# First sequence: bias tables loaded in two column halves, modulation chunks ten and eleven loaded later

## What was changed

It acts in the first sequence alone. The table of each of heads four to seven is loaded in two halves of its columns: the first when the buffer's old head has ended, the second when GpSimd has done its multiplication of the head before and the first half has landed. The first score group of a head waits for both. Chunk ten is asked for after the near keys of the second head pair have been copied and the near values of that pair have landed, and eleven after the multiplication of the second pair, ahead of w_ab. Their products move on TensorE: ten from behind head 1 to behind head 2, eleven from behind head 3 to behind head 5, and their transposes to behind heads 4 and 6. GpSimd's third multiplication of branch a also waits for product eleven.

```diff
--- before.py
+++ after.py
@@ -177,9 +177,10 @@
               ("qk", 1): [("modT", 4), ("modT", 5), ("mod", 6), ("mod", 7)],
               ("v", 1): [("modT", 6), ("modT", 7), ("mod", 8), ("mod", 9)],
               ("head", 1, 0): [("modT", 8), ("modT", 9)],
-              ("head", 1, 1): [("mod", 10)],
-              ("head", 1, 3): [("modT", 10), ("mod", 11)],
-              ("head", 1, 4): [("modT", 11)]}
+              ("head", 1, 2): [("mod", 10)],
+              ("head", 1, 4): [("modT", 10)],
+              ("head", 1, 5): [("mod", 11)],
+              ("head", 1, 6): [("modT", 11)]}
 LATE_AT = {4: 40960, 5: 57344, 6: 57344, 7: 49152, 8: 57344, 9: 49152, 10: 57344, 11: 57344}
 
 
@@ -496,7 +497,9 @@
 
     def table_loaded(s, h):
 
-        return (s_tab, s_tabc)[s == 0][h % 4], 16 * (max(s - 1, 0) * 2 + h // 4 + 1)
+        if s == 0:
+            return s_tabc[h % 4], 16 if h < 4 else 48
+        return s_tab[h % 4], 16 * ((s - 1) * 2 + h // 4 + 1)
 
     def sums_of(h):
 
@@ -1488,9 +1491,13 @@
             if s == 0 and h < 4:
 
                 pool.wait_ge(s_pv, group_index(0, 0, (h + 1) * NG[0]))
-                pool.dma_start(out=tabs[h][:], in_=G_d.ap()[h + 4]).then_inc(s_tabc[h], 16)
+                pool.dma_start(out=tabs[h][:, 0:NTB // 2], in_=G_d.ap()[h + 4][:, 0:NTB // 2]).then_inc(s_tabc[h], 16)
             if h:
                 pool_att_b(pool, s, h - 1)
+            if s == 0 and h < 4:
+
+                pool.wait_ge(s_tabc[h], 32)
+                pool.dma_start(out=tabs[h][:, NTB // 2:NTB], in_=G_d.ap()[h + 4][:, NTB // 2:NTB]).then_inc(s_tabc[h], 16)
         pool_att_b(pool, s, 7)
 
     def pool_att_b(pool, s, h):
@@ -1534,16 +1541,17 @@
         pool_k_mid(pool, s, 0)
         pool_k_near(pool, s, 0)
         pool_k_mid(pool, s, 1)
-        if s == 0:
-            pool_late(pool, 10)
         for hp in range(1, 4):
             pool_k_near(pool, s, hp)
             if s == 0 and hp == 1:
-                pool_late(pool, 11)
+                pool.wait_ge(s_va[1], 16)
+                pool_late(pool, 10)
             if hp < 3:
                 pool_k_mid(pool, s, hp + 1)
             pool_att_a(pool, s, hp - 1)
             if hp == 2:
+                if s == 0:
+                    pool_late(pool, 11)
 
                 pool.dma_start(out=wab[:], in_=wab_d.ap()).then_inc(s_wab, 16)
         pool.wait_ge(s_pv, group_index(s, 1, 6 * NG[1]))
@@ -1552,6 +1560,8 @@
 
     def pool_att_a(pool, s, hp):
 
+        if s == 0 and hp == 2:
+            pool.wait_ge(*full(("mod", 11)))
         pool.wait_ge(s_rdena, 2 * (s * 4 + hp + 1))
         pool.tensor_tensor(out=att[1][:, hp * S + 1024:hp * S + 2048], in0=num[hp % 2][:, 1024:2048], in1=den[:, 1024:2048], op=ALU.mult).then_inc(s_attf, 1)
 
```

## The computation

```
mod = silu(c) @ w_ada + b_ada            # 1024 x 6144, in 12 chunks of 512
sh1, sc1, gt1, sh2, sc2, gt2 = split(mod, 6)
h = rms_norm(x) * (1 + sc1) + sh1
q, k, v, gates = h @ w_in                # branch a: 8 heads, branch b: 8 heads
yb = neighbourhood_attention(qb, kb, vb) # scores + bias table of the head
ya = dilated_mixture_attention(qa, ka, va)   # far, middle and near keys
merged = sig(ga) * (ya @ w_branch_a) + sig(gb) * (yb @ w_branch_b)
x = x + gt1 * rms_norm(merged @ w_out)
h = rms_norm(x) * (1 + sc2) + sh2
x = x + gt2 * rms_norm(conv_ffn(h))
```

## Baseline

| what | value |
|---|---|
| time, median of 3 runs | 3243.11 us (3239.39 to 3246.2) |
| the profiled execution | 3236.59 us |
| its span on the core shown (the slowest) | 3234.8 us |
| TensorE busy | 3094.6 us, 96% |
| mean granted TensorE clock | 0.991 |
| modulation chunks 4 to 11, issue to landing | 9.3 least, 13.1 median, 21.7 us most |
| tables, GpSimd queue, issue to landing | 7.7 least, 16.2 median, 34.4 us most |
| TensorE's wait for the near values, second sequence | 1.2 us |

### Profiler output for the unedited kernel

One profiled execution on the slowest core, in us unless ns is written; L12 is line 12 of the kernel. 1 busy time (PEld: TensorE's weight loads), 2 busy tenths in 40 slices (PEclk: granted clock), 3 DMA queues, 4 the chain that ended last, 5 costly groups with the idle time before them and its releaser, 6 DMA issues.

```text
span 3234.8 us, 52968 instructions; the slowest of 8 cores (3212.2 to 3234.8 us)
## 1 busy us (share of the span) xinstructions
PE 3094.6 (96%) x18692; PEld 1603.1 (50%) x18692; DVE 1856.3 (57%) x2480; ACT 1416.9 (44%) x1922; POOL 790.7 (24%) x552
## 2 busy tenths in 40 slices
PE   4989899999999999999999999999999999999998
PEld 2454774444444445486444444444648544444443
DVE  3423465677775543356567877563335666777732
ACT  4353563344443326465344444332637433544511
POOL 2232220023441022331013333102332101333300
PEclk9999999999999999999999999999999999999999
DMA  9747464342645883447233331686444634242142
GB/s 209 147 95 144 101 123 119 93 103 41 118 83 125 202 219 80 92 117 154 84 106 84 66 65 27 163 218 166 100 108 103 144 88 106 61 91 36 25 129 104
DMA packets 239678, 359.20 MB, mean 111 GB/s; under 512 B 165168, under 2 KB 177968, under 8 KB 233392
## 3 DMA queue, kind: packets, MB, share of 16 engines
q1 hardware_dynamic: 211248, 228.13, 26.2%
q0 software_dynamic: 26768, 121.39, 21.7%
q10 hardware_dynamic: 1408, 6.30, 0.6%
HBM read 383.36 MB, written 75.83 MB: 142 GB/s over the span
## 4 chain that ended last, share of the span: by engine, by line
PE 81%; DMA 9%; DVE 4%; issue 2%; ACT 2%; SPq 1%; POOL 1%; ACTq 0%; DVEq 0%; POOLq 0%
PE ps L807 27%; PE ps L648 10%; PE ps L777 10%; PE ps L845 8%; PE ps L770 5%; PE ps L753 5%; PE ps L677 4%; PE ps L707 4%; PE ps L679 4%; DMA x_next<-x 2%; PE ps L609 2%; DMA stat<-sums 1%; DMA v_rows<-v_rows_b 1%; DMA w_v_b<-w_qkv 1%; DMA y<-x 1%
## 5 line engine op out<-in xcount | busy, mean ns | idle before, releaser
L807 PE MATMUL ps<-hT,w_up 128*128 128x512 bf16 x4224 | 918.0, 380 | 12.0 <-DVE t_val L1374 8.2
L807 PEld LDWEIGHTS ps<-hT,w_up 128*128 128x128 bf16 x4224 | 413.2, 98 | 511.4 <-issue 18.7
L1374 DVE SCALAR_TENSOR_TENSOR t_val<-ps,spt,t_val 128x384 f32<-128x384 f32 (+3 forms) x528 | 359.8, 744 | 174.6 <-ACT t_val L1052 167.6
L950 ACT ACTIVATE exp<-ps 128x1024 bf16<-128x1024 f32 (+7 forms) x432 | 382.3, 888 | 159.0 <-PE ps L679 139.5
L1430 POOL TENSOR_TENSOR gT<-t_gate,t_val 128x1024 bf16<-128x1024 f32 x132 | 308.4, 2352 | 431.6 <-DVE t_gate L1374 398.8
L845 PE MATMUL ps<-w_down,gT 128*128 128x512 bf16 x1824 | 394.3, 379 | 5.7 <-DMA w_down<-w_down 4.7
L1374 DVE SCALAR_TENSOR_TENSOR t_gate<-ps,spt,t_gate 128x384 f32<-128x384 f32 (+3 forms) x528 | 359.6, 744 | 27.3 <-ACT t_gate L1052 20.5
L777 PE MATMUL ps<-hT,w_gate 128*128 128x512 bf16 x1536 | 346.2, 379 | 0.0
L648 PE MATMUL ps<-hT,w_qk 128*128 128x512 bf16 x1536 | 333.2, 379 | 4.5 <-DVE v_rows_b L1196 4.5
L845 PEld LDWEIGHTS ps<-w_down,gT 128*128 128x128 bf16 x1824 | 178.2, 98 | 221.8 <-issue 7.5
L1052 ACT ACTIVATE t_gate<-ps,spt 128x1024 f32<-128x1024 f32 x132 | 158.5, 1205 | 217.4 <-POOL gT L1430 174.4
(11 more groups left out here) (197 smaller groups left out, 3699.7 us busy)
## 6 DMA issues: line engine op xcount, KB each, us to landing
w_up<-w_up POOLq DMA_DIRECT2D x66, 512.0 KB, 5.4
x_merge<-x SPq DMA_DIRECT2D x48, 512.0 KB, 5.1
x<-x_merge SPq DMA_DIRECT2D x48, 512.0 KB, 2.7
x<-x SPq DMA_DIRECT2D x48, 512.0 KB, 3.3
y<-x SPq DMA_DIRECT2D x48, 512.0 KB, 4.4
x_next<-x SPq DMA_DIRECT2D x32, 512.0 KB, 5.0
w_qk<-w_qkv POOLq DMA_DIRECT2D x48, 256.0 KB, 5.7
rden<-rden_rows SPq DMA_DIRECT2D x24, 512.0 KB, 5.2
```

The costliest lines, as they stand in the source:

```text
L807: i = pe.matmul(bank(4 * half + tcn), lhsT=wup[u % 3][:, half * 1024 + k * 128:half * 1024 + k * 128 + 128], rhs=hT[:, k * S + tcn * 512:k ...
L950: act.activation(out=tap(expb[p % NEXP], 1024, 0, [(512, 2), (1, cols)]), in_=bankap(b, 0, [(512, 2), (1, cols)]), func=AF.Exp, scale=0.12 ...
L1374: return dve.scalar_tensor_tensor(out=t[:, lo:hi], in0=bank(b, src, hi - lo), scalar=w, in1=t[:, lo:hi], op0=ALU.mult, op1=ALU.add)
```

## Expected

TensorE was taken to set the pace in the first sequence's two attention stages, with only short waits to win; -3 -3 -1 +1.3 +1.2 = -4.5 us gave 3238.6 us, range 3231 to 3246.

## On the chip

The kernel needs nearly the same time, 0.25% less.

The kernel after takes 3236.3 us (median of 21 runs) against 3243.11 us before. The ratio is 0.9975, with a 95% interval of 0.9968 to 0.9982: 0.25% faster, some 8 us.

What follows compares the result with a forecast made beforehand.

Steps and rivals of the forecast that it cites:

- within 0.2%: Whole kernel: time within 0.2% of the kernel before, chance 0.52; faster by over 0.2% had 0.36, slower by over 0.2% 0.12.
- both places of the gain: First sequence's two attention stages: 3 us of accumulator-bank waits in the first, 3 us plus 1 us for clock in the second.
- 3 us for the wait: Second attention stage: 3 us saved of TensorE's 4.88 us wait for the last near gather, by asking for chunk ten later.
- 1 for the lower clock after it: Second attention stage: 1 us saved for the lower TensorE clock that follows the pause at the last near gather.
- 3 of the 8.0 us of waits for accumulator banks: First attention stage, first eight heads: 3 us saved of TensorE's six waits for banks VectorE frees, held up by sum gathers.
- loads that land late: Second attention stage: chunks ten and eleven land about on time for their products, 1.2 us of stalls together.
- one more place where a product interrupts the scores: Second attention stage: one more modulation product breaks into the score pipeline, costing 1.3 us by the wait and copy around it.
- The feared slow side: Both chunks land at 17 to 21 us, TensorE idles some 6 us at each, clock falls, halves give nothing: +7, 3250 us.
- -3 -3 -1 +1.3 +1.2: In us: first-stage bank waits, second-stage near-gather wait, lower clock after it, one more product place, stalls for chunks ten and eleven.

## Looking back

### Why the prediction was right, and which of its terms were not

The prediction was 4.5 us faster, 3238.6 us, with 3231 to 3246 as its range; 3236.3 us lies inside, but so would have been no change at all, 3243.1. Its likeliest class, "within 0.2%", had 0.52, and the kernel came out 0.25% faster (ratio 0.9975, 0.9968 to 0.9982), which had 0.36; the interval reaches from 0.18 to 0.32%, across the border of the two classes. The direction and both places of the gain were right; three sizes and one mechanism were not, and that the time still fell inside the range is in part luck: the gain by stretches was 11.5 us instead of 7, the cost 3.8 instead of 2.5, and the two errors offset each other in part.

**The main cause.** In the kernel before, the 1 MB load of modulation chunk ten ran while the value rows were stored and gathered for branch a, and its removal from there is the largest part of the gain. TensorE's wait for the near values fell from 5.1 us to nothing (mean of eight cores), and the stretch from the request of chunk eight to the second near copy from 72.7 to 64.7 us. With that one request put back to where the kernel before has it, and all else left as in the kernel after, the stretch was 71.9 us and the wait 4.5 us. With the chunks' part of the change alone it was 64.5, with the table halves alone 72.5. The load held up the two value-row stores ahead of the last quarter of the gather: 11.1 us from quarter to quarter with it, 6.3 without, and 10.7 to 12.4 against 5.5 to 6.5 us over the cores of the kernels before and after. The Trainium skill, page "DMA: Bandwidth & Descriptors", section "Issuing engines are not separate DMA queues", says that transfers begun by different engines run on the same 16 DMA engines and interleave; this case's traces agree, as SyncE's two stores, from quarter to quarter of the gather, took 4.9 us longer with a GpSimd load in flight.

**The wait and the clock behind it were mis-sized.** The prediction had 3 us for the wait, leaving some 2 of it, and 1 for the lower clock after it. From 36 us behind the request of chunk eight to the second near copy, TensorE's idle time fell from 9.2 to 4.0 us, and the granted clock rose from a mean of 0.869 over 36.7 us to 0.954 over 28.7 us (1 is the 2.4 GHz level; what lies below is time spent at 1.2 GHz). Length times what the clock lacks is 4.8 us before and 1.4 after. So the terms are 5.2 for idle time and about 3.4 for the clock; they overlap a little, as the stretch shrank by 8.0. In the kernel before, TensorE stood still for 5 us and its clock then fell: on core 3 it took up work at 346.73 us, and ran at 0.50 of full clock until 352 (window, length, busy us of PE, PEld, DVE, ACT and POOL, granted clock, DMA share, GB/s):

```profile
346.70:352.00 5.30, 5.27 (x59) 4.77 (x60) 0.00 (x0) 1.02 (x1) 0.00 (x0) 0.50 1.10 256
```

In the kernel after, that pause is missing and with it most of the time at the lower clock.

**Branch b: near in size, by another sum.** The prediction took 3 of the 8.0 us of waits for accumulator banks, and nothing for the clock. The stage, from the first head to the request of chunk eight, got 3.5 us shorter in the kernel after and 4.0 with the table halves alone. Both profiles with whole tables have 139.0 us for it, and three with the pause between halves 134.8 to 135.5 (a fourth has 139.4, but on six of its cores the clock was down to 0.76 to 0.79 over the heads, where the others have 0.90 or more). The waits themselves fell only from 6.7 to 4.9 us on average; over the stage's first 70 us the time lost to a lower clock fell as well, from 6.8 to 5.1 us by the same product of length and clock, and behind them the clock was 1.00 on every core of both kernels. So 3 was near by luck: 1.8 us of waits and 1.7 of clock.

The steps seen by name are the first two gathers of sums. The first took 6.9 us to its store before, 4.6 after, and 7.1 when both halves were issued at once; the second 8.8, 6.9 and 7.6. Later gathers did not get faster: the third went from 4.7 to 5.5 us, the fourth stayed at 8.3, the fifth went from 4.5 to 5.8, and second halves are now loaded beside them. How much of the stage's gain comes from the pause between halves is not settled: with both halves at once it took 137.3 us, between 139.0 and 135.5. The Trainium skill, same page, section "Queues, rings and completion order", has each DMA engine take turns between queues, packet by packet. By that rule a smaller transfer shortens the time of sharing and not the rate of it. The traces agree in so far as the amount in flight tells the gathers apart: in the kernel after, the first, beside a single half table, took 4.2 to 5.2 us, and the fourth, beside the second half of one table and the first half of the next, 7.1 to 10.7. In the kernel before, the fourth, beside a whole table, took 6.8 to 9.2, and those behind the last table 4.2 on average.

**The cost was put on the wrong step.** The prediction charged 1.2 us for loads that land late and 1.3 for one more place where a product interrupts the scores. Neither is what happened. Chunk ten was asked for at 364.55 us on core 3, landed at most 10.8 us later and was multiplied from 377.27 without waiting for it; chunk eleven was asked for at 408.56 and multiplied at 422.30. Yet in the last three stretches, from the second near copy to the request of w_out, 3.8 us of the gain were lost. Product ten had moved from behind head 1 to behind head 2, where VectorE's copies wait for GpSimd's multiplication of the first pair; the addition that frees the product's bank stands behind those copies, so TensorE waited 2.1 to 2.6 us instead of 0.5, and its granted clock in that stretch was 0.944 instead of 1.000. With product ten behind head 3 instead, four places and late loads kept, the three stretches took 89.3 us instead of 92.9, against 89.1 before: the fourth place and the late requests cost some 0.2 us, and the place behind head 2 nearly all of it. The feared slow side, with both loads landing at 17 to 21 us, did not appear: over the eight cores the two landed in 7.7 to 10.8 us.

**The sum.** Predicted -3 -3 -1 +1.3 +1.2. Measured by stretches -3.5 for branch b, -8.0 for the value gathers with their clock, +3.8 for the rest, -7.6 in all. The errors went opposite ways, gain and cost both too small.

### What to carry to other kernels

- When a trace shows a wait at the end of a chain of small stores and gathers, look for a large load of another queue that overlaps it and isn't needed yet; putting that load off was worth 8 us in its stretch for a visible wait of 5, since the granted clock fell behind the wait as well.
- A product slipped between heads costs what stands ahead of it in the queue of the engine that frees its bank. Look at that engine's rows at the new place, and not only whether the data has landed: one head further the same product was 3.6 us cheaper.
- Gains of a tenth of a per cent drown in the time of the slowest of eight cores (with a dozen runs the intervals were some 0.2% to either side), but stretches between fixed instructions, averaged over the cores, tell them apart.

### What the runs showed that was not expected

- The lower clock behind a 5 us wait cost about two thirds as much as the wait itself (3.4 us beside 5.2 us of idle time).
- The granted clock fell around a wait of only 2.1 to 2.6 us: 0.944 on average over the 30.8 us in which it lies, and 1.000 over the same stretch when the product, and with it the wait, was moved out of it. The wait alone does not settle it: with chunk ten asked for as early as in the kernel before, and its product still behind head 2, the same wait stood on all eight cores, and the clock fell on three of them (0.94, 30.1 us) and stayed at 1.00 on five (28.4 us). What sets them apart stays open.
- In the kernel before, the last value-row store of 192 KB took 7.71 us to land with the 1 MB load in flight; the median of the six such stores from 325 to 350 us on that core was 5.1. The chain that ended last has it (start, us, what):

```profile
335.62 7.71 DMA v_rows<-v_far
```
